# An encoder layer with 16,384 experts on eight cores: repeated rows of the second expert table are fetched once, and their weights added up

### What does this kernel compute?

```python
def peer_ffn(x, w_q, sub_keys, u_table, v_table):
    ...
    q = (xt @ w_q).reshape(T, PEER_HEADS, 2, PEER_SUBKEY_DIM)
    s = jnp.einsum("thjc,hjnc->thjn", q, sub_keys).astype(jnp.float32)
    s_top, i_top = lax.top_k(s, PEER_TOPK)
    cand = s_top[:, :, 0, :, None] + s_top[:, :, 1, None, :]
    ...
    best, c = lax.top_k(cand, PEER_TOPK)
    ...
    experts = (i1 * N_KEYS + i2).reshape(T, PEER_HEADS * PEER_TOPK)
    gates = jax.nn.softmax(best, axis=-1).reshape(T, PEER_HEADS * PEER_TOPK)
    ...
        u = u_table[eb]
        h = jnp.einsum("td,tkd->tk", xb, u).astype(jnp.float32)
        w = (gb * jax.nn.gelu(h, approximate=False)).astype(xb.dtype)
        return jnp.einsum("tk,tkd->td", w, v_table[eb])
...
x = layer_norm(DEEPNORM_ALPHA * x + y, ln2_g[l], ln2_b[l])
```

### What was edited?

The numbers of all 4,096 chosen experts of the core are laid out as one list in every partition (`chosen`): ScalarE makes diagonal matrices of them, TensorE multiplies these with ones, ScalarE copies the result. VectorE searches that list for each choice; if the first place at which its expert stands is not its own, the row number for v is made too large, and the gather leaves that row out. The list holds the second half first; choices of the second half are searched in that half only. The weights are no longer put into one matrix for each gather: for each half, two one-hot tables (`at_row`: the partition, `at_col`: the gather at which the expert's row stands) are multiplied on TensorE, token by token, so that weights of the same expert add up (`smat`, all 16 matrices of a half). The order of the gathers changes: 18 of u, then v and u in turn, then 18 of v. The choice of the second half moves ahead of the first dot product.

```diff
-SECOND, TURN = 2, 7
+BC = 243
+
+TURN = 7
+N_EXP = NK * NK
+LEAD, BEFORE_0, BEFORE_1, BEFORE_F = 18, 4, 6, 8
...
-        rows_order = [("u", 0)] + [r for n in range(GATHERS - 1) for r in (("u", n + 1), ("v", n))] + [("v", GATHERS - 1)]
+        rows_order = [("u", n) for n in range(LEAD)]
+        rows_order += [r for n in range(GATHERS - LEAD) for r in (("v", n), ("u", LEAD + n))]
+        rows_order += [("v", n) for n in range(GATHERS - LEAD, GATHERS)]
...
             for k, (table, n) in enumerate(rows_order):
-                if table == "u" and n % (GATHERS // 2) == 0:
-                    pool.wait_ge(idx_made, n // (GATHERS // 2) + 1)
+                if n % (GATHERS // 2) == 0:
+                    pool.wait_ge(idx_made if table == "u" else vidx_made, n // (GATHERS // 2) + 1)
                 m = NCH + k
                 free_slot(m)
+                of = idx if table == "u" else vidx
                 pool.indirect_dma_start(out=raw[m % RAW][:, :], out_offset=None, in_=t_in[table],
-                                        in_offset=bass.IndirectOffsetOnAxis(ap=idx[:, n:n + 1], axis=0),
+                                        in_offset=bass.IndirectOffsetOnAxis(ap=of[:, n:n + 1], axis=0),
+                                        bounds_check=N_EXP - 1, oob_is_err=False,
                                         ).then_inc(rows_in[m % RAW], 16)
...
+            def list_diag(g):
...
+                for b in range(KQ):
+                    n = half * TOPK + KQ * j + b
+                    last = act.activation(diag[:, g % 2, b, :], ident[:, :], ACT.Copy, scale=ef[:, n:n + 1])
+                last.then_inc(diag_made, 1)
+
+            def list_copy(g):
+
+                half, j = divmod(g, KQ)
+                act.wait_ge(list_mm, g + 1)
+                at = HALF_E * (1 - half) + j * WIDE
+                act.activation(chosen[:, at:at + WIDE], list_bank(g), ACT.Copy).then_inc(list_made, 1)
...
+            def place_weights(half):
+
+                cols = slice(half * TOPK, (half + 1) * TOPK)
+                act.wait_ge(dot_made, (half + 1) * TOPK)
+                act.activation(gl[:, cols], hdot[:, cols], ACT.Gelu).then_inc(gelu_h, 1)
+                rows = slice(half * 2 * OWN, (half + 1) * 2 * OWN)
+                act.wait_ge(w_turned, half + 1)
+                act.activation(wT[rows, :], psS[1][rows, OWN:2 * OWN], ACT.Copy).then_inc(wT_made, 1)
+                act.wait_ge(s_mm, half + 1)
+                act.activation(smat[:, half, :, :].rearrange("p n t -> p t n"),
+                               weights_bank(half).rearrange("p (t n) -> p t n", n=TOPK), ACT.Copy).then_inc(s_made, 1)
...
-            def weigh(n):
-
-                dve.wait_ge(gelu_h, n + 1)
-                if n >= 2:
-                    dve.wait_ge(v_used, n - 1)
-                dve.tensor_scalar(smat[:, n % 2, :], fold[:, :], gl[:, n:n + 1], gw[:, n:n + 1], ALU.mult, ALU.mult).then_inc(s_made, 1)
-
+            def find_first(half):
+
+                dve.wait_ge(list_made, 2 * KQ)
+                dve.wait_ge(ranks, 4)
+                cols = slice(half * TOPK, (half + 1) * TOPK)
+                for e in range(2):
+                    c = slice(half * TOPK + 8 * e, half * TOPK + 8 * e + 8)
+                    last = dve.max_index(first_at[:, c], ef[:, c], chosen[:, 0:HALF_E if half else 2 * HALF_E])
+                link(last)
+                link(dve.tensor_tensor(differs[:, :], first_at[:, cols], own_at[:, cols], ALU.not_equal))
+                dve.scalar_tensor_tensor(vidx[:, cols], differs[:, :], float(N_EXP), idx[:, cols], ALU.mult, ALU.add).then_inc(vidx_made, 1)
...
+            def places():
+
+                dve.wait_ge(f_turned, 1)
+                link(dve.tensor_copy(lT[:, :], psS[1][:, 0:OWN]))
+                dve.tensor_single_scalar(kfT[:, :], lT[:, :], 7, ALU.logical_shift_right)
+                link(dve.tensor_single_scalar(pfT[:, :], lT[:, :], P - 1, ALU.bitwise_and))
+                dve.tensor_tensor(at_row[:, :, :], bc(iota128[:, :], 1, [P, OWN, P]), bc(pfT[:, :], 2, [P, OWN, P]), ALU.is_equal)
+                for half in range(2):
+                    ks = iota32[:, (1 - half) * TOPK:(2 - half) * TOPK]
+                    last = dve.tensor_tensor(at_col[:, half, :, :], bc(ks, 1, [P, OWN, TOPK]), bc(kfT[:, :], 2, [P, OWN, TOPK]), ALU.is_equal)
+                last.then_inc(places_made, 1)
+                dve.wait_ge(places_made, 1)
...
+            def place(half):
+
+                dve.wait_ge(wT_made, half + 1)
+                rows = slice(0, (half + 1) * 2 * OWN)
+                there = at_col[rows, half, :, :]
+                dve.tensor_tensor(there, there, bc(wT[rows, :], 2, [(half + 1) * 2 * OWN, OWN, TOPK]), ALU.mult).then_inc(weights_placed, 1)
+
+            choose(1)
             dve.wait_ge(xr_mm, 4)
             for n in range(GATHERS):
+                if n == BEFORE_0:
+                    find_first(0)
+                if n == BEFORE_1:
+                    find_first(1)
+                    link(dve.tensor_reduce(head_of[:, :], ident[:, :].rearrange("p (i t) -> p i t", t=OWN), AX.X, ALU.add))
+                    spread_firsts()
+                if n == BEFORE_F:
+                    places()
+                    second_norm_rows()
+                if n == TOPK + 1:
+                    spread_weights(0)
+                if n == TOPK + 2:
+                    place(0)
 
                 m = row_at["u", n]
                 dve.wait_ge(*gathered(m))
                 u_ = raw[m % RAW]
                 dve.scalar_tensor_tensor(u_[:, :], u_[:, :], 1.0, xrep[:, :], ALU.mult, ALU.mult,
                                          accum_out=hdot[:, n:n + 1]).then_inc(dot_made, 1)
-                weigh(n)
-                if n == SECOND:
-                    choose(1)
-                    second_norm_rows()
+            spread_weights(1)
+            place(1)
...
+            def list_row(g):
+
+                pe.wait_ge(diag_made, g + 1)
...
+                pe.matmul(list_bank(g), ones[:, :], diag[:, g % 2, :, :].rearrange("p b c -> p (b c)"),
+                          start=True, stop=True).then_inc(list_mm, 1)
...
+            def place_weights(half):
+
+                pe.wait_ge(w_spread, half + 1)
+                turn_spread(half, OWN).then_inc(w_turned, 1)
+                pe.wait_ge(weights_placed, half + 1)
+                rows = slice(0, (half + 1) * 2 * OWN)
+                for t in range(OWN):
+                    last = pe.matmul(weights_bank(half)[:, t * TOPK:(t + 1) * TOPK], at_row[rows, t, :], at_col[rows, half, t, :],
+                                     start=True, stop=True)
+                last.then_inc(s_mm, 1)
...
             for n in range(GATHERS):
+                half, r = divmod(n, TOPK)
+                if r == 0:
+                    if half == 1:
+                        pe.wait_ge(rows_made, 1)
+                    place_weights(half)
+                    pe.wait_ge(s_made, half + 1)
 
                 m = row_at["v", n]
                 pe.wait_ge(*gathered(m))
-                pe.wait_ge(s_made, n + 1)
                 for c in range(REP):
-                    last = pe.matmul(ps[BANK_N[0]][c * OWN:(c + 1) * OWN, :], smat[:, n % 2, :], raw[m % RAW][:, c * WIDE:(c + 1) * WIDE],
+                    last = pe.matmul(ps[BANK_N[0]][c * OWN:(c + 1) * OWN, :], smat[:, half, r, :], raw[m % RAW][:, c * WIDE:(c + 1) * WIDE],
                                      start=n == 0, stop=n == GATHERS - 1)
                 last.then_inc(v_used, 1)
```

More of the change, by code:

```diff
@@ L47 @@
 GATHERS = OWN * PH * TOPK // P
+HALF_E = TOPK * P
 LOWEST = -3.0e38
@@ L188, in layer @@
         raw = [sb(f"raw{s}", [P, UNIT]) for s in range(RAW)]
-        (xT,), (skT,) = overlaid(
+        (xT,), (skT, _), (chosen,), (at_row,) = overlaid(
             "held_x", 16,
             [("xT", [P, KT, TOK], f32)],
-            [("skT", [P, HJ, NK], f32)])
-        (kT,), (left, cand, cand2, hit, tv, ti, best, ci, cab, eb, pk, idx, gw, hdot, gl, smat, bst) = overlaid(
+            [("skT", [P, HJ, NK], f32), ("chosen_held", [P, HALF_E], f32)], [("chosen", [P, 2 * HALF_E], f32)],
+            [("at_row", [P, OWN, P], f32)])
+        (kT,), (left, cand, cand2, hit, tv, ti, best, ci, cab, eb, pk, idx, gw, hdot, gl, bst, ef, first_at, differs, vidx,
+                 spread_, lT, pfT, kfT, wT) = overlaid(
             "held_k", 16,
@@ L202, in layer @@
              ("idx", [P, GATHERS], u32), ("gw", [P, GATHERS], f32), ("hdot", [P, GATHERS], f32), ("gl", [P, GATHERS], f32),
-             ("smat", [P, 2, OWN], f32), ("bst", [P, 4], f32)])
-        (axp, xc, t_r, t_i, dec, dsq, lru_w), (rows_, padq, pmx), (ax, _, xrt), (qp, x1r, gr, br, yr, yn, lnT) = overlaid(
+             ("bst", [P, 4], f32), ("ef", [P, GATHERS], f32), ("first_at", [P, GATHERS], u32), ("differs", [P, TOPK], f32),
+             ("vidx", [P, GATHERS], u32), ("spread_", [P, 2, HALF_H, TOPK], f32), ("lT", [P, OWN], u32),
```

(120 more changed lines are left out.)

### Where does the old version spend its time?

One profiled execution on the slowest core, in us unless ns is written; L12 is line 12 of the kernel. 1 busy time (PEld: TensorE's weight loads), 2 busy tenths in 40 slices (PEclk: granted clock), 3 DMA queues, 4 the chain that ended last, 5 costly groups with the idle time before them and its releaser, 6 DMA issues.

```text
span 990.0 us, 9676 instructions; the slowest of 8 cores (988.0 to 990.0 us)
## 1 busy us (share of the span) xinstructions
PE 725.1 (73%) x3944; PEld 377.1 (38%) x3944; DVE 317.3 (32%) x622; ACT 170.0 (17%) x321; POOL 106.2 (11%) x121
## 2 busy tenths in 40 slices
PE   2899999898899989999998976656656445333333
PEld 0555655555576646666664631101012021000000
DVE  3124434344344222112124212101023266444443
ACT  1134134413415110121001211000001020000001
POOL 1002120212012000000000000000000424333300
PEclk9989988988888888988888997575567655555555
DMA  9999999999999999999999999999999999999995
GB/s 282 343 336 340 342 338 342 339 340 339 341 339 335 344 339 336 344 340 339 296 337 343 346 329 341 346 337 335 344 345 330 343 339 341 334 342 340 336 340 176
DMA packets 47035, 329.55 MB, mean 333 GB/s; under 512 B 5232, under 2 KB 5392, under 8 KB 10768
## 3 DMA queue, kind: packets, MB, share of 16 engines
q1 hardware_dynamic: 37584, 261.64, 78.0%
q0 software_dynamic: 9216, 67.11, 19.8%
q10 hardware_dynamic: 192, 0.19, 0.1%
HBM read 328.66 MB, written 0.26 MB: 332 GB/s over the span
## 4 chain that ended last, share of the span: by engine, by line
DMA 59%; PE 33%; DVE 5%; issue 1%; SPq 1%; ACT 1%; POOL 0%; POOLq 0%; DVEq 0%; ACTq 0%
PE ps L905 15%; DMA raw<-in_w_ax 12%; PE ps L939 9%; DMA raw<-in_v,idx 8%; DMA raw<-in_u,idx 7%; DMA raw<-in_w_out 7%; DMA raw<-in_w_a 7%; DMA raw<-in_w_mem 4%; DMA raw<-in_w_wq 4%; DMA raw<-in_w_diff 3%; DMA raw<-in_w_k 3%; DMA raw<-in_w_q 3%; DMA raw<-in_w_v 2%; PE ps L1065 2%; DVE raw L877 1%; PE ps L950 1%
## 5 line engine op out<-in xcount | busy, mean ns | idle before, releaser
L905 PE MATMUL ps<-xT,raw 128*128 128x256 f32 x1024 | 259.5, 418 | 22.8 <-DMA raw<-in_w_ax 19.4
L905 PEld LDWEIGHTS ps<-xT,raw 128*128 128x128 f32 x1024 | 213.1, 211 | 82.7 <-DMA raw<-in_w_ax 32.3
L1123 PE MATMUL ps<-raw,smat 128*32 128x512 f32 x256 | 61.9, 1060 | 118.6 <-DMA raw<-in_v,idx 97.8
L939 PE MATMUL ps<-raw,xoT 128*32 128x512 f32 x736 | 109.7, 667 | 15.5 <-DMA raw<-in_w_mq 14.4
L877 DVE SCALAR_TENSOR_TENSOR raw<-raw,ps 128x2048 f32<-128x2048 f32 x32 | 73.2, 2286 | 75.1 <-DMA raw<-in_u,idx 70.5
L417 ACT ACTIVATE quarters_<-ps 128x512 f32<-128x512 f32 (+3 forms) x71 | 39.6, 564 | 328.2 <-PE ps L939 328.2
L939 PE MATMUL ps<-raw,merged 128*32 128x512 f32 x256 | 50.3, 886 | 37.0 <-DMA raw<-in_w_out 16.2
L1123 PEld LDWEIGHTS ps<-raw,smat 128*32 128x32 f32 x256 | 6.7, 140 | 171.2 <-DMA raw<-in_v,idx 142.0
L400 POOL DMA_INDIRECT raw<-in_u,idx x32 | 30.1, 942 | 378.4 <-DVE idx L762 331.4
L950 PEld LDWEIGHTS ps<-ident,quarters_ 128*128 128x128 f32 (+1 forms) x264 | 31.9, 157 | 62.3 <-issue 52.4
L664 DVE COPY kT<-ps 128x256 f32<-128x256 f32 x16 | 6.8, 425 | 140.8 <-PE ps L905 140.8
(11 more groups left out here) (227 smaller groups left out, 606.7 us busy)
## 6 DMA issues: line engine op xcount, KB each, us to landing
raw<-in_w_g SPq DMA_DIRECT2D x48, 1024.0 KB, 31.9
raw<-in_w_ax SPq DMA_DIRECT2D x16, 1024.0 KB, 32.5
raw<-in_w_a SPq DMA_DIRECT2D x16, 1024.0 KB, 33.0
raw<-in_w_k SPq DMA_DIRECT2D x16, 1024.0 KB, 31.2
raw<-in_w_q SPq DMA_DIRECT2D x16, 1024.0 KB, 30.6
raw<-in_w_lru SPq DMA_DIRECT2D x16, 1024.0 KB, 30.6
raw<-in_w_v SPq DMA_DIRECT2D x16, 1024.0 KB, 18.5
raw<-in_w_diff SPq DMA_DIRECT2D x16, 1024.0 KB, 35.1
```

What stands on the lines that cost most here:

```text
L905: last = pe.matmul(psW[w % 2][:, 0:TOK], weights[:, k, :], xT[:, k, :], start=k == 0, stop=k == KT - 1)
L939: last = pe.matmul(ps[GROUPS[e][3]][OWN * k:OWN * (k + 1), 0:c.stop - c.start], stationary(fam, of, j, k), weights[:, k, c], start=first, ...
L1123: last = pe.matmul(ps[BANK_N[0]][c * OWN:(c + 1) * OWN, :], smat[:, n % 2, :], raw[m % RAW][:, c * WIDE:(c + 1) * WIDE], start=n == 0, sto ...
```

### What were the times without the change?

| | us |
|---|---|
| median of 3 runs (992.65 to 998.33) | 993.13 |
| profiled execution, its own time | 991.85 |
| its span (slowest core; the others 988.0 to 989.5) | 990.0 |
| PE, DVE, ACT, POOL busy in it | 725.1, 317.3, 170.0, 106.2 |
| bytes moved | 329.55 MB, mean 333 GB/s |
| of those, by the gathers' queue | 67.11 MB in 9,216 packets |

### What was predicted before the run?

Transfers were taken to bound the gathers, with slack on VectorE. About 14 us saved against 13 us of waits, some probably shorter, gave -3 us: 990 us predicted, range 976 to 1004.

### What happened to the run time?

New time over old: 1.0047, so close to no change.

| | us |
|---|---|
| changed kernel, median of 20 runs | 998.32 (993.25 to 1004.77) |
| kernel before, median of 20 runs | 992.18 (990.44 to 1004.32) |
| ratio, 95% interval | 1.0047 (1.0025 to 1.0069) |
| profiled execution of the changed kernel, its own time | 1003.21 |
| its span by core, 0 to 7 | 1001.1, 998.5, 996.6, 998.8, 990.2, 989.3, 989.0, 989.7 |

The change made the kernel slightly slower: 0.25 to 0.69% by this interval.

A forecast was written before the change was run, and what follows sets the result against it.

The forecast's parts named there:

- the DMA engines busy without a gap: Gathers before the change: DMA engines 99 to 100% busy at about 340 GB/s, about 3.1 us a gather.
- 14.5% of the rows of v repeated: Gathers of the second table: share of repeated rows among 4,096 choices a core, against 11.5% for even draws.
- 14 us saved on the path: Gathers of the second table: leaving out repeated rows saves about 14 us of 99 us for 32 gathers.
- refills of slots behind the dot products: Start of the gathers: queue empty before the refills behind the seventh and ninth dot products, about 8 us.
- slots that wait for the first placed weights: Later in the gathers: slots wait for gelu, transposition and 32 small products, about 5 us.
- the discount on them: Sum of the terms: some of the waits probably shorter than reckoned, taking -14 + 13 to -3 us.

### Why the prediction missed by a little, on the wrong side

**Main cause of the outcome.** With the queue kept full the change would save 14.0 us of transfers, but its own added work, placed where it was, leaves the DMA engines waiting for free slots (the 1 MB buffers that the gathers fill) and costs 15.2 us. Both numbers come from taking one part away at a time. From the second half's key scores to the second norm's sums (the stage) the cores needed, in the mean, 189.5 us before and 190.7 to 190.9 after. With all of u gathered first, and the searches and the large comparison moved behind the 8th, 12th and 15th dot product, so that the waits all but vanish and the work stays, they needed 175.6 us, and the whole kernel 978.5 us, a ratio of 0.9882 (0.9865 to 0.9898) to the kernel before. With that order and every row fetched they needed 189.6. So 189.6 less 175.6, 14.0, is what the left-out rows are worth when nothing waits, and 190.8 less 175.6, 15.2, is what the order and place of the added work cost. Of these 15.2 us, 11.0 to 12.8 are seen in the trace as idle time of the 16 DMA engines (17.4 and 19.2 us in two executions of the changed kernel, 6.4 in the kernel with the waits removed, counted from 785 us to the last gather's end). The other 2.4 to 4.2 are mostly time in which these engines were busy: 168.1 and 170.5 us of the stage against 166.1, partly because more bytes fell into the stage (56.9 and 57.4 MB against 56.5). Why stays open.

The two parts also depend on each other. The changed kernel with every row fetched needed 200.3 us of stage: with all transfers in place the waits cost 10.7 us (200.3 less 189.6), and in that order leaving rows out is worth only 9.5 (200.3 less 190.8), since part of what is saved turns into more idle time.

**What bounds the gathers, and what is saved: right.** The forecast had the DMA engines busy without a gap before the change, 14.5% of the rows of v repeated, and 14 us saved on the path. 15.2% are left out (624 of 4,096 rows a core, 5.11 MB), and the saving is 14.0 us when the queue stays full. That the share came so near is in part luck: even draws give 11.5%, and the step from there to 14.5% was a guess that no row supported. A row left out costs the queue next to nothing, a packet of 9 ns for one of 384; the changed kernel with every row fetched took 1007.1 us, with a stage of 200.3.

**Where the waits are: right.** The forecast named two places: refills of slots behind the dot products that come after the searches and the large comparison, and slots that wait for the first placed weights. The DMA engines' time has holes in just these two: in two executions of the changed kernel 2.7 to 9.7 us idle between 830 and 860 us, depending on the core, and 7.2 to 9.5 between 874 and 900. With all of u first the second is gone and the stage is 9.7 us shorter than the changed kernel's; moving the searches and the comparison behind later dot products takes off another 5.6.

**The step that failed: the size of the waits, and the discount on them.** The sum was 14 us saved against 13 us of waits (8 for the first, 5 for the second), and the forecast then took another 2 us off because some of the waits would probably be shorter, for which no row gave a reason. That left a gain of 3 us. In their sum the waits were not 2 us shorter: idle time of the DMA engines rose from 4.7 us before to 17.4 in one execution of the changed kernel (12.7 more) and to 19.2 in another (14.5 more), and the cost by experiment is 15.2. With 14.0 saved and 15.2 lost the stage grew by 1.2 us.

The term that was sized too low is the second wait: put at 5 us, it is about 8. The first was put at 8 and is smaller, 5.5 us in the mean of the cores in one execution and 7.3 in the other. That the sum of 13 came as near as it did is luck, since the two errors offset each other. The second wait's chain runs from the 16th dot product over gelu, transposition, 32 small products and a copy to the first used rows of v, and takes from 861.9 to 884.2 us on one core of the changed kernel. The products alone are 13.83 us of it, 0.43 us each, for matrices of only 16 columns, at a granted clock of 0.50 (1.2 GHz); ahead of them TensorE had done nothing for 31.6 us, and then a transposition of 0.4. What TensorE loads for each as its weights is a table of 128 columns, and these weight loads fill the time (13.72 of 13.83 us). The Trainium skill, page "TensorE: Matmul & The Clock Gate", section "LDWEIGHTS (loading the stationary operand)", says that a load takes as long for 32 rows as for 128, since only the columns count; the trace agrees: the products of the second half load 128 rows instead of 64 and take 13.84 us on the same core at the same granted clock of 0.50.

**From the stage to the time.** A stage 1.2 to 1.4 us longer makes part of the 6 us between the medians of 998.3 and 992.2, whose ratio is 1.0047 (1.0025 to 1.0069). Timed again on one chip, the changed kernel took 993.2 us and the kernel before 991.0, a ratio of 1.0023 (0.9988 to 1.0059), with the mean core 2.1 us and the slowest 2.2 us later. Alone, this second pair would not tell the two kernels apart. In the first 20 executions of the changed kernel the slowest core stood 5.1 us behind the mean of the eight, in those of the second timing 3.2 (3.0 for the kernel before there), so a wider spread of its cores probably makes part of the first difference. On the cores that were late in its profiled execution the time was lost ahead of the change: they began the stage at 799.9 to 802.4 us, the others at 791.7 to 795.1. What widened the spread, and about 1 us between the stage and the core in the second timing, stays open.

### What carries over to other kernels?

Where transfers set the end, bytes saved count in full only as long as the queue is never empty (here 14.0 us with the waits gone, 9.5 with them): count, for each slot, when the engine that frees it gets there with the added work, and put that work where the engine is ahead of the queue. An intermediate result that several transfers depend on (a list to search, weights to place) should be needed last: here the same work, done later and with the other table's gathers ahead of what depends on it, turned +0.2 to +0.5% into -1.2%. And when waits are found by reckoning, they belong in the sum in full, unless a row gives a number for the discount.

### What did the runs show of the hardware?

While VectorE compared two tables of 4,096 elements a partition (TENSOR_TENSOR, both inputs in SBUF, 4.43 us), a gather issued from GpSimd 0.35 us after its start took 4.94 us instead of 0.99. It did so on all eight cores of all six profiled executions that have this instruction (4.93 to 4.94 us), so it is no chance; a gather issued during the search of the list (FIND_INDEX8, 4.42 us, one long input) or during a dot product with one input in PSUM took its usual 0.99. A shorter instruction of the same kind (`at_col` times the weights, 0.69 us, both inputs in SBUF) stretched a gather issued 0.21 us after its start to 1.35 us on one core. Both issues ended 0.86 us after VectorE's instruction did, so each was held until about its end.

In the changed kernel the long issue falls into the first hole; what it costs there by itself no run shows, and the next gather waits for the dot product behind the comparison in any case. With the searches late, 1.6 us of idle time are left in the stretch that follows it (860 to 874 us, mean of the cores). The Trainium skill, page "SBUF — State Buffer", section "Who interferes with whom", says that a VectorE instruction with two SBUF inputs contends with a GpSimd instruction that reads SBUF. The trace agrees if the issue reads its row numbers there, where their table lies; what it shows is the delay, about 4 us, and not the port.
